# Rotary rows gathered by transfers and rotated in a dense tile, in place of a permutation on TensorE

## The diff under test

The permutation matmul, its tables over all 128 partitions and the two products from PSUM go. A q or k chunk is copied whole from PSUM to `qT` or `kT` by ScalarE, and its first 80 partitions to `stg` by VectorE. Once the four chunks of a tensor are there, four transfers write the rotary rows (16 of each of two heads, and the first 8 again) to a scratch in DRAM, and two read them back into dense tiles of 128 partitions by 512 columns (own rows, and partner rows). There two products and one add rotate them, and eight transfers write the rotated rows over those in `qT` or `kT`. The dense list is ordered anew: first q, then k, then v and gate chunks; the rotation of q is issued near the end of k, that of k inside the v and gate chunks. The gate of branch A goes to `za` at once, in chunks dealt out over most stretches (none in the sixth and the last), and the division multiplies it in later. The first two loads of weights for the gates move forward, and eight of the chunks for branches B and C move from the last stretch to the one before. Half of the second stretch's q and k moves in front of the first stretch, together with the last v chunks.

```diff
+    def dmas(self, e, pairs, reads=(), writes=(), semkey=None):
+        self.deps(e, reads, writes)
...
+        for out, in_ in pairs:
+            d[1] += 16
+            self.eng[e].dma_start(out=out, in_=in_).then_inc(d[0], 16)
...
-        add("GA%d" % hf, w_in[:, OFF_GA + 256 * hf:OFF_GA + 256 * hf + 256], 8)
+                if g == 1 and s == 2:
+                    add("GA%d" % hf, w_in[:, OFF_GA + 256 * hf:OFF_GA + 256 * hf + 256], 8)
...
+        stg = [multi[:, 4096 * i:4096 * i + 4096].bitcast(F32) for i in range(2)]
...
+        TUs = [es_.enter_context(sb("TU", [128, 2, 512], F32)) for _ in range(2)]
+        ropeC = es_.enter_context(sb("ropeC", [128, 512], F32))
+        rots = [multi[:, 11264:11776], rp[:, 0:256].bitcast(BF16)]
+        scrR = [nc.dram_tensor("scrR%d" % i, [8, 24, 512], F32).ap() for i in range(2)]
...
-        def rope_chunks(hf, g, jj, which, tb):
...
-                iq = st["iq"] = ring_next("qb", NQB)
-                sch.op("act", lambda e: e.activation(out=qbs[iq], in_=banks[bx][:, :], func=AF.Copy),
-                       reads=[bkey(bx)], writes=[("qb", iq)])
...
-                sch.op("dve", lambda e: e.tensor_tensor(out=t1s[i1][:, :], in0=banks[bx][:, :], in1=ropeC[:, sl],
-                                                        op=ALU.mult), reads=[bkey(bx), ("ropeC", 0), ("ropeC", 1)], writes=[("t1", i1)])
...
-                sch.op("pe", lambda pe: pe.matmul(banks[by][:, :], lhsT=perm[:, :], rhs=qbs[iq], start=True,
-                                                  stop=True), reads=[("qb", iq), "perm"], writes=[bkey(by)])
-                sch.op("dve", lambda e: e.tensor_tensor(out=t2[:, :], in0=banks[by][:, :], in1=ropeS[:, sl],
-                                                        op=ALU.mult), reads=[bkey(by), ("ropeS", 0), ("ropeS", 1)], writes=[("t2", i2)])
-                sch.op("pool", lambda e: e.tensor_tensor(out=dst[:, sl], in0=t1[:, :], in1=t2[:, :], op=ALU.add),
-                       reads=[("t1", i1), ("t2", i2)], writes=[(dn, slot, tb)])
-            return [c0, c1], late
+        def qk_chunks(w, which):
...
+            scr = scrR[which].rearrange("(tb h) r n -> h r tb n", h=2)
...
+                    sch.op("act", lambda e: e.activation(out=dst[:, sl], in_=banks[b][:, :], func=AF.Copy),
+                           reads=[bkey(b)], writes=[(dn, jj, tb)])
+                    sch.op("dve", lambda e: e.tensor_copy(out=st[0:80, sl], in_=banks[b][0:80, :]),
+                           reads=[bkey(b)], writes=[("st", which, tb)])
+                    if tb == 3:
+                        if jj == 1:
+                            wq.release(idx[wname])
+                        gather()
+                out_ += [c0, c1]
+
+            def gather():
+                sk = [("st", which, tb) for tb in range(4)]
+                prs = []
+                for d0, r0, r1 in ((0, 0, 16), (16, 0, 8)):
+                    for h in range(2):
+                        prs.append((scr[h, d0:d0 + r1 - r0, :, :],
+                                    st[64 * h + r0:64 * h + r1, :].rearrange("p (tb n) -> p tb n", tb=4)))
+                sch.dmas("sp", prs, reads=sk, writes=[("scrR", which)], semkey="rw%d" % which)
+                for u in (1, 0):
+                    sch.dma("sp", out=TU[:, u, :], in_=scrR[which][:, 8 * u:8 * u + 16, :], reads=[("scrR", which)],
+                            writes=[("TU", which, u)], semkey="rr%d%d" % (which, u))
+
+            def rotate():
+                for (e_, u, tab, tk) in (("pool", 1, ropeS, "ropeS"), ("dve", 0, ropeC[:, :], "ropeC")):
+                    sch.op(e_, lambda e: e.tensor_tensor(out=TU[:, u, :], in0=TU[:, u, :], in1=tab, op=ALU.mult),
+                           reads=[tk, ("TU", which, u)], writes=[("TU", which, u)])
+                sch.op("dve", lambda e: e.tensor_tensor(out=rot, in0=TU[:, 0, :], in1=TU[:, 1, :], op=ALU.add),
+                       reads=[("TU", which, 0), ("TU", which, 1)], writes=[("rot", which)])
+                for tb in range(4):
+                    sch.dmas("sp", [(dst[64 * h:64 * h + 16, tbsl(tb)], rot[32 * tb + 16 * h:32 * tb + 16 * h + 16, :])
+                                    for h in range(2)], reads=[("rot", which)], writes=[(dn, jj, tb)],
+                             semkey="ro%d%d" % (which, tb))
+            return out_, rotate
...
-                       reads=[bkey(b), ("t1", i1)], writes=[("t1", i1)])
-                sch.op("pool", lambda e: e.tensor_tensor(out=accn[:, jj, sl], in0=accn[:, jj, sl], in1=t1[:, :],
-                                                         op=ALU.mult),
-                       reads=[("accn", jj), ("t1", i1)], writes=[("accn", jj)])
+                       reads=[bkey(b), ("t1", i1)], writes=[("za", 2 * hf + jj, tb)])
+            return [c0, c1]
...
+        fill = v0[6] + v0[7] + q1 + k1[:4]
+        also(fill, 8, lambda: (rotq0(), rotk0()))
+        todo += [(15, f_) for f_ in fill]
...
-        ebr_load()
+        mem_ch = [km_chunk(0), vm_chunk(0), km_chunk(1), vm_chunk(1)] + [f_ for kp in range(8) for f_ in vB_chunks(0, kp)]
+        gl = [[f_ for jj in range(2) for tb in range(4) for f_ in ga_chunks(hf, jj, tb)] for hf in range(2)]
+        ga = [gl[0][0:4], gl[0][4:6], gl[0][6:10], gl[0][10:12], gl[0][12:16], [], gl[1][0:4], gl[1][4:8], gl[1][8:12],
+              gl[1][12:16], []]
...
-                dense = interleave(qk_jobs(w + 1), v_list(w), 3)
+                q_, rotq = qk_chunks(w + 1, 0)
+                k_, rotk = qk_chunks(w + 1, 1)
+                v_ = v_list(w)
+                if w == 10:
+                    v_, mem_ch = mem_ch[:8], mem_ch[8:]
+                t_ = spread(v_, ga.pop(0))
...
+                also(k_, len(k_) - 3, rotq)
+                also(t_, 4 if w == 10 else 6, rotk)
+                dense = q_ + k_ + t_
             else:
-                for i in range(2):
-                    dense += [km_chunk(i), vm_chunk(i)]
-                for kp in range(8):
-                    dense += vB_chunks(0, kp)
+                sch.inherit("rp", ("rot", 1))
+                ebr_load()
+                dense = list(mem_ch)
                 for n in range(5):
-                    dense.insert(4 * n + 3, ebr_half)
+                    dense.insert(2 * n + 1, ebr_half)
...
-        for f_ in fin_list(1, 1, pre, 0):
+        fin_in(1, 1, pre, 0, 2, 4, 0)
+        for f_ in pre:
             f_()
```

More of the change, by code:

```diff
@@ L105, in dma @@
         self.eng[e].dma_start(out=out, in_=in_).then_inc(d[0], 16)
+        tok = ("d_" + semkey, d[0], d[1], "dma_" + semkey)
+        self.commit(tok, reads, writes)
+        return tok
+    def dmas(self, e, pairs, reads=(), writes=(), semkey=None):
+        self.deps(e, reads, writes)
+        if semkey not in self.dsem:
+            self.dsem[semkey] = [self.nc.semaphore("d_" + semkey).__enter__(), 0]
+        d = self.dsem[semkey]
+        for out, in_ in pairs:
+            d[1] += 16
+            self.eng[e].dma_start(out=out, in_=in_).then_inc(d[0], 16)
         tok = ("d_" + semkey, d[0], d[1], "dma_" + semkey)
@@ L236, in build @@
     c_ident = din("c_ident", [128, 128], BF16)
-    c_perm = din("c_perm", [128, 128], BF16)
-    c_ropeC = din("c_ropeC", [16, S])
-    c_ropeS = din("c_ropeS", [16, S])
+    c_ropeC = din("c_ropeC", [128, 512])
+    c_ropeS = din("c_ropeS", [128, 512])
     c_mask = din("c_mask", [128, 2, 2, 512], BF16)
@@ L367, in build @@
         multi = es_.enter_context(sb("multi", [128, 8 * 23 * 64], BF16))
-        ropeC = multi[:, 0:4096].bitcast(F32)
-        ropeS = multi[:, 4096:8192].bitcast(F32)
+        stg = [multi[:, 4096 * i:4096 * i + 4096].bitcast(F32) for i in range(2)]
         maskA = multi[:, 8192:10240].rearrange("p (m h x) -> p m h x", m=2, h=2)
-        NQB = 3
-        qbs = [multi[:, 10240 + 512 * i:10752 + 512 * i] for i in range(NQB)]
+        ropeS = multi[:, 10240:11264].bitcast(F32)
         ebr = multi[:, :].rearrange("p (h w q) -> p h w q", h=8, w=23)
-        perm = es_.enter_context(sb("perm", [128, 128], BF16))
         t1s = [es_.enter_context(sb("t1", [128, 512], F32)) for _ in range(3)]
-        t2s = [es_.enter_context(sb("t2", [128, 512], F32)) for _ in range(2)]
-        tXs = [es_.enter_context(sb("tX", [128, 512], F32)) for _ in range(3)]
+        TUs = [es_.enter_context(sb("TU", [128, 2, 512], F32)) for _ in range(2)]
+        ropeC = es_.enter_context(sb("ropeC", [128, 512], F32))
+        t2s = [TUs[0][:, i, :] for i in range(2)]
+        tXs = [TUs[1][:, 0, :], TUs[1][:, 1, :], ropeC[:, :]]
         rcA = es_.enter_context(sb("rcA", [128, 32], F32))
@@ L384, in build @@
         rp = es_.enter_context(sb("rp", [128, 448], F32))
+        rots = [multi[:, 11264:11776], rp[:, 0:256].bitcast(BF16)]
         colm = es_.enter_context(sb("colm", [128, 3, 64], BF16))
         qcs = [memT[:, 2 * i:2 * i + 2, :].rearrange("p c n -> p (c n)") for i in range(4)]
```

(167 more changed lines are left out.)

11 lines of the change are left out of this document (removed).

## The computation

```python
def _rope_partial(t, pos):                 # t (B,H,S,64); first 16 dims only
    half = ROPE_DIM // 2                   # 8
    inv = ROPE_THETA ** (-jnp.arange(half) * 2.0 / ROPE_DIM)
    ang = pos[:, None] * inv[None, :]
    cos, sin = jnp.cos(ang), jnp.sin(ang)
    t1, t2 = tf[..., :half], tf[..., half:]
    rot = jnp.concatenate([t1 * cos - t2 * sin, t2 * cos + t1 * sin], axis=-1)
    return jnp.concatenate([rot, t[..., ROPE_DIM:]], axis=-1)

h = _rmsnorm(x, pre_norm)
parts = split(h @ w_in)
for g, (window, dilation) in enumerate(((128, 1), (512, 4), (2048, 16))):
    q, k = (_rope_partial(_heads(parts[3 * g + i], 8), pos) for i in (0, 1))
    v = _heads(parts[3 * g + 2], 8)
    o, l = _dilated_attention(q, k, v, dilation, 64)
out_a = sum over g of softmax(l) * o
# B: 2-D neighbourhood attention; C: cross-attention into mem
y = (gates_a * ((out_a * silu(g_a)) @ w_branch_a) + gates_b * (...) + gates_c * (...)) @ w_out
return x + _rmsnorm(y, post_norm)
```

## Where the time went without the edit

| | |
|---|---|
| time, median of 3 runs (lowest to highest) | 1131.96 us (1131.51 to 1135.07) |
| the profiled execution's own time | 1139.68 us |
| its span on the slowest core (of 1115.2 to 1138.3) | 1138.3 us |
| PE (TensorE matmul) busy | 1007.8 us, 89% |
| DVE (VectorE) busy | 507.8 us, 45% |
| ACT (ScalarE) busy | 509.3 us, 45% |
| POOL (GpSimd) busy | 381.9 us, 34% |
| chain of waits: PE | 64% of the span |
| chain of waits: DMA | 15% of the span |

### Profiler output for the unedited kernel

How to read it: one execution, slowest core, us unless ns; L and a number is a source line. 1 busy time by engine, 2 the same in 40 slices (tenths; PEclk the granted TensorE clock), 3 DMA queues, 4 the chain that set the end, 5 groups by cost and what they waited for, 6 DMA issues and landing times.

```text
span 1138.3 us, 19759 instructions; the slowest of 8 cores (1115.2 to 1138.3 us)
## 1 busy us (share of the span) xinstructions
PE 1007.8 (89%) x6256; PEld 497.6 (44%) x6256; DVE 507.8 (45%) x761; ACT 509.3 (45%) x764; POOL 381.9 (34%) x334
## 2 busy tenths in 40 slices
PE   2669999999999999678969998887879999999996
PEld 2444555555555544443333533332334444444442
DVE  3475457566644778123324434343222222222266
ACT  3565654333456444334545566555312222222474
POOL 1034343344663444356422122212243434333200
PEclk9799999999999999889979999999989999999998
DMA  9887122131351305925222143413440408010187
GB/s 174 256 121 72 20 28 30 19 38 40 39 75 20 39 4 55 123 52 86 56 51 48 30 76 57 76 33 64 67 65 1 56 2 111 1 20 1 70 282 260
DMA packets 82789, 77.30 MB, mean 68 GB/s; under 512 B 14784, under 2 KB 71104, under 8 KB 82112
## 3 DMA queue, kind: packets, MB, share of 16 engines
q0 software_dynamic: 55200, 30.41, 23.3%
q1 hardware_dynamic: 27488, 45.63, 14.0%
HBM read 97.64 MB, written 8.59 MB: 93 GB/s over the span
## 4 chain that ended last, share of the span: by engine, by line
PE 64%; DMA 15%; DVE 5%; issue 5%; ACT 4%; POOL 4%; SPq 2%; DVEq 0%; ACTq 0%; POOLq 0%
PE psall L416 30%; PE psall L335 21%; PE psall L767 3%; PE psall L820 3%; DMA scrB<-rcB 3%; DMA rp<-rpbg 3%; SPq L105 2%; DMA rcB<-t 2%; DMA xs<-x 2%; PE psall L1072 2%; DMA ring<-w_in 2%; DMA rcB<-tX 2%; POOL multi L676 1%; PE psall L511 1%; DMA out<-on 1%
## 5 line engine op out<-in xcount | busy, mean ns | idle before, releaser
L416 PE MATMUL psall<-hT,ring 128*128 128x512 bf16 x1536 | 372.9, 384 | 1.5 <-ACT vA L459 1.0
L416 PEld LDWEIGHTS psall<-hT,ring 128*128 128x128 bf16 x1536 | 141.7, 99 | 177.1 <-issue 36.4
L335 PE MATMUL psall<-hT,ring 128*128 128x512 bf16 x768 | 182.6, 381 | 1.1 <-DVE rcB L439 1.1
L1193 ACT ACTIVATE sg<-psall,mb_sb 128x512 f32<-128x512 f32 x96 | 66.3, 690 | 189.4 <-PE psall L335 179.5
L1204 DVE TENSOR_TENSOR tt<-psall,sg 128x512 f32<-128x512 f32 x96 | 66.1, 692 | 187.1 <-ACT sg L1193 165.1
L416 PE MATMUL psall<-ring,hT 128*128 128x256 bf16 x1024 | 140.1, 287 | 5.6 <-ACT vA L459 4.8
L416 PEld LDWEIGHTS psall<-ring,hT 128*128 128x128 bf16 x1024 | 109.8, 118 | 39.0 <-issue 17.6
L515 POOL TENSOR_TENSOR qT<-t,t 128x512 bf16<-128x512 f32 x48 | 65.3, 1361 | 181.5 <-DVE t L513 133.5
L335 PEld LDWEIGHTS psall<-hT,ring 128*128 128x128 bf16 x768 | 75.4, 98 | 93.2 <-issue 3.7
L503 DVE TENSOR_TENSOR t<-psall,multi 128x512 f32<-128x512 f32 x96 | 66.2, 690 | 99.0 <-ACT multi L498 88.4
L776 ACT ACTIVATE pA<-psall 128x896 bf16<-128x896 f32 (+1 forms) x80 | 78.0, 975 | 66.3 <-PE psall L767 51.7
(11 more groups left out here) (107 smaller groups left out, 1120.4 us busy)
## 6 DMA issues: line engine op xcount, KB each, us to landing
ring<-w_in POOLq DMA_DIRECT2D x44, 512.0 KB, 7.9
xs<-x SPq DMA_DIRECT2D x16, 512.0 KB, 5.3
out<-on SPq DMA_DIRECT2D x16, 512.0 KB, 4.0
t<-scrB SPq DMA_DIRECT2D x44, 128.0 KB, 2.9
accn<-x SPq DMA_DIRECT2D x8, 512.0 KB, 12.1
accd<-x SPq DMA_DIRECT2D x8, 512.0 KB, 7.8
accd<-scrA SPq DMA_DIRECT2D x8, 512.0 KB, 6.5
rp<-rpbg SPq DMA_DIRECT2D x16, 224.0 KB, 3.1
```

The costliest lines, as they stand in the source:

```text
L335: m = pe.matmul(banks[bank_i][0:ncols, 0:n_], lhsT=wv[:, c, col0:col0 + ncols], rhs=r, start=(c == 0), stop=(c == nchunk - 1))
L416: m = pe.matmul(banks[bank][:, cols], lhsT=lhs_fn(c), rhs=rhs_fn(c), start=(c == 0), stop=(c == 7))
L1193: sch.op("act", lambda e: e.activation(out=sgs[b][:, :], in_=banks[b][:, :], func=AF.Sigmoid, bias=mb_sb[:, b * 8 + nch:b * 8 + nch + 1]), ...
```

## Forecast, written ahead of the run

TensorE was taken to set the pace between 110 and 450 us. Removed permutation matmuls gave 33 us, less 8 for the writes home and 5 at the bias table, so 20 us: forecast 1110 us, range 1095 to 1130.

## Measured

New time over old: 1.192, so slower.

The changed kernel took 1351.24 us (median; 1345.90 to 1356.28), against 1133.39 us for the kernel before in the same runs: a ratio of 1.192, with a 95% interval of 1.186 to 1.198. It is slower by 218 us. In some executions of any of these kernels the cores of one die run at a lower granted clock and the time is some per cent longer; all times here are of executions without that. The matmuls did become fewer, but TensorE was busy for 1015.9 us where it had been for 1007.8, and its share of the span fell from 89% to 76%.

A forecast was written before the change was run, and what follows sets the result against it.

The forecast's parts named there:

- The way out and back: For each q and k: four writes to the scratch and two reads back, each with a 2.4 us landing, some 8 us.
- the way home: Eight writes of rotated rows over q or k, at 0.56 us an issue plus a 2.4 us landing, some 7 us.
- the first part: The transfers out to the scratch and back, taken as hidden behind six chunks or more of the list.
- the second: The writes home, mostly behind three to five chunks; 5 us charged for the middle stretch without gates, 3 us for the others.
- VectorE was counted at nothing: Between 110 and 450 us VectorE and GpSimd lose work but bound nothing there, so no gain was counted.
- The strongest way to be slower: Every stretch waits for its last write back, 12 x 4 us, giving about 1147 us; slower was given 0.10 overall.
- full granted clock: Between 110 and 450 us TensorE sets the pace, with 48 us of matmuls in 50 at full granted clock.
- The other 88 permutation matmuls: Those of the 96 removed that lie outside the opening, 0.379 us each, making 33 us on the path.
- 5 us lost at the table: From 450 us on, less TensorE work covers the bias table's loads through one buffer once gates move out; 5 us charged.

## Afterwards

### Why the prediction was wrong

The forecast was 1110 us, with 84 chances in 100 of being faster; the time was 1351 us, 218 us more than before. The main cause is the trip of the rotary rows through the scratch and back. In each stretch it is made twice, for q and for k, one behind the other in the one list of SyncE, and the next stretch's scores wait for the end of the second. With all those transfers left out (q and k then stay unrotated) and everything else kept, the kernel took 1132.5 us: the transfers and the waits for them carry the whole loss. Between the profiled executions of these two kernels 199 us of it lie in branch A (594 us against 395) and 16 in the opening (first score at 109.6 us against 93.2).

- *The way out and back was put at some 8 us, the way home at some 7 us.* The way home was right: eight issues of 0.6 us and a landing of 1.8 to 2.3 us. The way out and back was too short: in one stretch of the changed kernel q's first row left at 204.0 us and the rotation could begin at 216.2, 12 us. The reads, 256 KB each, took 5.0 us from the second issue on (4.7 to 5.9 in branch A, with one of 9.6), where I had used the 2.4 us of a 16 KB transfer. The rows out landed 4.5 us behind their last issue here, and in other stretches 2.4, as I had put it. The Trainium skill (DMA: Bandwidth & Descriptors, section Anatomy of one DMA) gives a fixed 2.0 us and then bytes over 436 GB/s; by that 256 KB would land in an estimated 2.6 us. The trace doesn't agree, and it decides; the page's fit is for transfers that GpSimd issues, and these came from SyncE, two at a time.
- *The list was to hide the first part behind six chunks or more; the second, with mostly three to five chunks behind it, was charged 3 us for most stretches and 5 us for one, 8 us in all.* This is the step that failed. I set each trip by itself against the chunks of its list, as if k's trip began when k's data were there. The two share one queue that works in order. In the stretch named, ScalarE copied k's last chunk out of PSUM at 211.6 us, but k's rows went out only at 223.8: VectorE, standing at q's rotation, had them staged at 219.6, and SyncE then still had most of the eight issues that bring q home ahead of them. Both trips filled 38 us, and a stretch took 49.5 us on average (594 / 12), where it had taken 34.4. That SyncE's order is enough to hold k back shows with the rotation on GpSimd alone: k's rows were staged at 219.2 us and left at 232.1, behind q's way home. Writing k out ahead of q's way home, with q's rotation behind k's staging copies in VectorE's list too and nothing removed, took 1269.7 us and so gave back 81. The same section of the Trainium skill (DMA: Bandwidth & Descriptors) says that DMA engines wait on no semaphore and that the issuing sequencer does. The trace agrees for the issuer: SyncE's 14 issues for a tensor take about 8 us, and for the rest of each trip's 19 us or so it stood at its waits, with the other tensor's transfers behind it. What a second issuing queue for k would have given back no run shows.
- *VectorE was counted at nothing, as an engine that does not bound this part.* The products of the rotation stand in VectorE's list too, and while they wait for the read (184 us in the run), the evictions of the products with v out of PSUM, the masks and the staging copies behind them wait as well. TensorE's waits on these evictions were 66 us. It isn't the cause by itself: with the whole rotation on GpSimd those waits went, the scores waited 231 us for k's rows instead, and the time rose to 1378 us.
- *The strongest way to be slower was that every stretch waits for its last write back, 12 x 4 us, 1147 us.* The mechanism was named rightly and sized too small: the scores' waits for k's rows were 105 us, some 9 us a stretch, and with VectorE's waits and the clock a stretch was 15 us longer. With k's transfers alone left out the time was 1214.0 us, 137 less; q's trip alone still cost 82 us.
- *TensorE was taken at full granted clock.* That held for the kernel before (0.99 from 110 to 450 us). With a wait in each stretch the granted clock averaged 0.82 from 110 to 700 us. In the run without k's transfers it was 0.50 to 0.55 for 6.4 us behind a wait of 5.6 us, the lower of its two levels (1.2 GHz) for most of that time, and 24 matmuls took 5.0 us there and 2.8 us behind it, at 1.00. So a wait costs more than its length: the same matmuls kept TensorE busy for 1015.9 us in the changed kernel (with 103 of 6160 records missing) and for 987.7 with the transfers left out.
- *The other 88 permutation matmuls were to make 33 us on the path, with 5 us lost at the table.* Even with the transfers gone the time was 1132.5 us, none of the 33 us better. Branch A was only 17 us shorter, the opening 6 us longer, and the table of biases ended at 594 us against 599, its loads going one by one through one buffer. From the last score to the sigmoids it was 6 us longer, so the 5 us for the table were near. With a second buffer in both kernels, which cut the table from 142 to 121 us in the kernel before, the kernel without transfers took 1113.0 us and the kernel with the permutation 1123.1. So the change without its transfers is worth about 10 us there; what the permutation alone is worth no run shows, as the gates and the order of the list moved with it. In that pair branch A was 19 us shorter, and why not by 33 stays open.

### What to carry to other kernels

Before trading a matmul for a chain of transfers, write down the whole chain for all tensors that share an issuing queue, in the order of that queue, and ask whether the sum ends inside the stretch: here the two trips filled 38 us, where a stretch had taken 34. That the transfer engines are busy only a third of the time says nothing about it. In these runs an instruction that waited for a transfer held back all that stood behind it in its engine's list, on SyncE and on VectorE alike, so sends go ahead of waits: the first half of every trip before the second half of any. And the summed length of the matmuls taken away is not the gain: of 33 us on the path the kernel without transfers kept none with one buffer for the table, and about 10 us with two, against a kernel with the permutation and two.

### What the runs showed of the hardware that I had not expected

- An issue on SyncE isn't one price: the rows out cost 0.42 us each (median; 265 ns to 2 us), the reads 0.64, the 16 KB writes home 0.58 to 0.62.
- Two reads of 256 KB, each 128 rows of 2 KB, landed 4.7 to 5.9 us behind the second issue in the stretches of branch A, with one of 9.6, while the 16 KB writes home landed in 1.8 to 2.3 us (medians), with the transfer engines busy only a third of the time.
